# Row turns by halves in unit order, a down unit's low part in the activation buffer, and a reordered norm chain in a two-block hybrid model

## Chip, cores and metric

The kernel runs on one core of a Trainium2 chip. The metric is the device time of one execution in microseconds (us), the median of several runs. The core has five engines that work side by side, each through its own queue in order: PE (matrix products; PEld is its weight load), DVE and ACT (vector and activation work), POOL (vector work), and SP, which here only issues loads. They meet through semaphores; a wait at the head of a queue holds everything behind it on that engine.

## What is computed

Two residual blocks on x of 256 tokens x 1024 features, all in f32. The first is attention (8 heads, causal) beside a gated convolution, and a feed-forward; the second has depth 2, once with forgetting attention (16 heads), once with a state-space recurrence, each followed by a feed-forward. Feed-forwards are 2816 wide.

```python
# first block
h = rms_norm(x, norm1_g); q, k, v, u = split(h @ w_in)
attn = moba_attention(rope(rms_norm(q)), rope(rms_norm(k)), v)
conv = silu(layer_norm(depthwise_conv(glu(u + glu_b), 31 taps)))
x = x + concatenate([attn, conv]) @ w_out
h = rms_norm(x, norm2_g)
x = x + (silu(h @ w_gate) * (h @ w_up)) @ w_down
# second block, i = 0 (fox_mixer) and i = 1 (s5_mixer)
m = mixer(rmsnorm(x, mix_pre_gain[i]))
x = x + rmsnorm(m, mix_post_gain[i])
h = rmsnorm(x, ffn_pre_gain[i])
x = x + rmsnorm(swiglu(h, w_gate[i], w_up[i], w_down[i]), ffn_post_gain[i])
# fox_mixer: scores + cumulated log_sigmoid(f) differences, softmax, o * sigmoid(gate), o @ w_out
# s5_mixer: u = h @ w_in; complex recurrence per group; y = gelu(C x + d u)
#           y = y * sigmoid(y @ w_glu); return y @ w_out
```

## The kernel before

**Products and units.** Each f32 operand is split into a high part (rounded to the type that PE takes at speed) and a low part (the rest), and a product is made as three: high by high, high by low, low by high. Weights stream in *units* of 128 x 2048 f32 (1 MB), in one fixed order over all layers: `w_in`, o1 (first output projection, 4 units), f1 (gate and up, then down), fox (attention projection), o2, f2, s (`s_w_in`, then glu), o3, f3. For each unit SP loads into one of four raw slots `wraw` (`load_unit`, L385 to L393); ACT writes the high part (`split_high`, L404 to L412) into a ring `whi` of two, DVE subtracts and writes the low part (`split_low`, L414 to L418) into a ring `wlo` of two; PE uses them. Counting semaphores `hi_done`, `lo_done` and `unit_used` carry the state. Some units are *early*: their high part goes into a buffer of its own, named in a table by layer and unit, so that it needn't wait for the ring, and the low part into the raw slot itself (`wrawlow`) unless `early_low` names a place. The slot's next load waits accordingly:

```python
held = n in self.early and n not in self.early_low
return self.used if held else self.lo_done
```

**Order.** Each engine's program is written out by hand, one block each for PE, ACT, DVE, POOL and SP; what stands where in a block is the order on that engine. Activations stand with features on partitions as `actH` and `actL` (high and low), 8 pieces of 128 features (KT = 8) by two rows of 128 tokens (RT = 2).

**Row turns.** Ahead of f1 and of the attention projection (tag `fp`) the residual x is turned from tokens to features: PE transposes four pieces of one row at a time (`pe_row_turn`, L603 to L610), ACT makes the high parts (`act_row_turn`, L618), DVE the low ones (`dve_row_turn`, L625), counted by `act_ready`. The two rows share PSUM banks: a turn of row 1 waits for row 0's low parts of the same half. PE uses the result in `mm_first_rows` (L481 to L493), four k-steps each of L478 (high by high), L479 (low weights) and L480 (low activations), in the order row 0 with unit 0, row 1 with unit 0, row 0 with unit 1, row 1 with unit 1. Turns of row 1 are put between: its first half in the middle of the first of these four, its second half in the middle of the second. On DVE the order is written in `add_and_turn` (L2439) for both places.

**The norm chain.** The convolution's layer norm runs along the attention's end: channel sums on PE, centring on DVE (`cacc`, L2400), squares on ACT, their sum over channels on DVE (L2405), a column sum on PE (`second_sums`, L1625 to L1630), the copy out (L2407), the root on POOL (`pool_rstd`, L727 to L734), a diagonal matrix on DVE (`diag`, L2411), its spread on PE (`spread_norm`, L1634), and the normed rows (L2417) and their low parts (L2422), which o1's third and fourth unit use (L506). POOL's queue holds complex products for the recurrence's tables (`cmul`, L1230) ahead of the root.

**Preparation.** During f1, POOL and PE make the recurrence's tables in 16 blocks (`pool_prep`, `pe_prep`, L972 to L996), stored to DRAM and loaded back (`OTab`, ACT's queue; the T table into two pairs of raw slots, SP's queue).

**Block copies.** The attention projection comes out in eight blocks of 512 features; `block_out` (L2070 to L2085) on ACT evicts both rows of a block from PSUM, scaled by the row's root. Blocks 3 and 4 are the keys and queries (`ka`, `qa`) of heads 8 to 15; they come out while PE, ACT and DVE work on heads 0 to 7.

**Recurrence and tail.** After s_w_in PE transposes the mixer's input; ACT puts it into `Ur` (L2193) and PE transposes that (L1812) and multiplies with the table. `pe_ffn` ends each feed-forward with `mm_last_rows`: row 0's products of the last units first, then row 1's, so that row 0's norm can begin; `last_units` says for how many units.

## Time and profile before

| | |
|---|---|
| median of 3 runs | 1003.52 us (1003.16 to 1004.63) |
| the profiled execution | 1001.74 us, its span 1000.0 us |
| mean granted TensorE clock | 0.995 |
| PE busy | 965.2 us (97%) |
| DVE busy | 583.5 us (58%) |
| ACT busy | 506.6 us (51%) |
| POOL busy | 305.0 us (31%) |

The span is the time between the first and the last instruction of the profiled execution; its own device time is 1.7 us longer. PE is busy nearly throughout, so the rest of the time to be found lies in its pauses and in the ends of the program. A busy share is an average; a stage has its own.

### The profile page before, as it was taken

How to read it: one execution, taken by the hardware profiler on the slowest of the kernel's cores; microseconds unless marked ns; L12 is line 12 of the kernel's file. 1: busy time of each engine (PE TensorE's matmuls, PEld its weight loads, DVE VectorE, ACT ScalarE, POOL GpSimd, SP SyncE). 2: the span in 40 equal slices, each digit the busy share in tenths (PEclk: the TensorE clock that was granted, in tenths of full speed). 3: DMA queues.
4: the chain of work that ended last, by engine and by line, in shares of the span. 5: the costliest groups of instructions: out<-in, count | busy, mean ns of one | idle time of the engine just before them, and what ended most of it. 6: DMA issues, size and time to landing. Idle time of an engine off the chain costs nothing.

```text
span 1000.0 us, 14273 instructions
## 1 busy us (share of the span) xinstructions
PE 965.2 (97%) x5438; PEld 800.1 (80%) x5438; DVE 583.5 (58%) x641; ACT 506.6 (51%) x721; POOL 305.0 (31%) x331
## 2 busy tenths in 40 slices
PE   8999889999999999999999999999978999999997
PEld 6987667788788878788888888888868888888885
DVE  4899774454554555565765545447566764545444
ACT  6765555444443467445664454435256564444332
POOL 5770437877899316761020000000000020000000
PEclk9999999999999999999999999999989999999999
DMA  9842026677867656545356557555963455657541
GB/s 337 268 133 79 1 87 223 217 221 221 273 224 231 199 174 225 170 126 169 107 190 193 185 173 247 178 200 184 401 236 104 151 167 181 199 168 252 170 167 42
DMA packets 133827, 186.79 MB, mean 187 GB/s; under 512 B 5904, under 2 KB 104720, under 8 KB 133264
## 3 DMA queue, kind: packets, MB, share of 16 engines
q1 hardware_dynamic: 109632, 158.28, 48.7%
q10 hardware_dynamic: 24144, 27.81, 8.0%
q8 instruction: 35, 0.57, 0.2%
q14 instruction: 16, 0.13, 0.0%
HBM read 174.54 MB, written 15.73 MB: 190 GB/s over the span
## 4 chain that ended last, share of the span: by engine, by line
PE 79%; DVE 6%; DMA 5%; POOL 3%; ACT 3%; issue 3%; ACTq 0%; SPq 0%; POOLq 0%; DVEq 0%
PE ps L506 23%; PE ps L478 14%; PE ps L480 14%; PE ps L479 14%; DMA wraw<-in_s_w_glu 3%; DVE cacc L2320 2%; DMA O_dram<-ob 2%; PE ps L827 1%; PE ps L1040 1%; ACT whi L412 1%; PE ps L458 1%; PE ps L460 1%; PE ps L459 1%; PE ps L1059 1%; POOL otmp L972 1%
## 5 line engine op out<-in xcount | busy, mean ns | idle before, releaser
L418 DVE TENSOR_TENSOR wlo<-wraw,whi 128x2048 fp32r<-128x2048 f32 x129 | 307.2, 2383 | 308.0 <-ACT whi L412 308.0
L412 ACT ACTIVATE whi<-wraw 128x2048 fp32r<-128x2048 f32 x129 | 246.9, 1915 | 270.2 <-PE ps L480 162.3
L478 PE MATMUL ps<-whi,actH 128*128 128x512 f32 x640 | 257.9, 403 | 2.4 <-ACT qa L2079 1.5
L480 PE MATMUL ps<-whi,actL 128*128 128x512 f32 x640 | 250.2, 391 | 0.0
L479 PE MATMUL ps<-wlo,actH 128*128 128x512 f32 x640 | 249.4, 390 | 0.0
L478 PEld LDWEIGHTS ps<-whi,actH 128*128 128x128 f32 x640 | 120.3, 188 | 28.9 <-issue 2.3
L480 PEld LDWEIGHTS ps<-whi,actL 128*128 128x128 f32 x640 | 120.1, 188 | 26.2
L479 PEld LDWEIGHTS ps<-wlo,actH 128*128 128x128 f32 x640 | 120.5, 188 | 22.4
L744 POOL TENSOR_SCALAR ss<-ss 128x1 f32<-128x1 f32 x8 | 1.8, 220 | 439.4 <-ACT sg L714 439.3
L506 PE MATMUL ps<-whi,gH 128*128 128x512 f32 x256 | 80.6, 393 | 0.0
L506 PE MATMUL ps<-wlo,gH 128*128 128x512 f32 x256 | 79.6, 390 | 0.0
L506 PE MATMUL ps<-whi,gL 128*128 128x512 f32 x256 | 79.5, 389 | 0.0
L506 PEld LDWEIGHTS ps<-whi,gL 128*128 128x128 f32 x256 | 48.1, 188 | 10.1
L506 PEld LDWEIGHTS ps<-wlo,gH 128*128 128x128 f32 x256 | 48.1, 188 | 10.1
L506 PEld LDWEIGHTS ps<-whi,gH 128*128 128x128 f32 x256 | 47.4, 188 | 10.5 <-issue 1.2
L458 PE MATMUL ps<-actH,whi 128*128 128x256 f32 x160 | 45.6, 285 | 0.2 <-DVE wlo L418 0.2
L459 PE MATMUL ps<-actL,whi 128*128 128x256 f32 x160 | 45.3, 283 | 0.0
L460 PE MATMUL ps<-actH,wlo 128*128 128x256 f32 x160 | 45.3, 283 | 0.0
L865 ACT ACTIVATE gH<-ps 128x512 f32 (+1 forms) x33 | 19.8, 600 | 43.2 <-PE ps L827 43.2
L1090 ACT ACTIVATE p<-ps,nmax 128x128 f32<-128x128 f32 (+1 forms) x48 | 19.7, 416 | 37.3 <-DVE nmax L1109 37.3
L2320 DVE SCALAR_TENSOR_TENSOR cacc<-hpad,vectors,cacc 128x256 f32<-128x256 f32 x84 | 38.0, 528 | 0.0
L981 POOL TENSOR_TENSOR rtb<-rtb,otmp 128x512 f32<-128x512 f32 x16 | 34.3, 2142 | 1.3
(441 smaller groups left out, 1542.0 us busy)
## 6 DMA issues: line engine op xcount, KB each, us to landing
wraw<-in_ffn_w_gate SPq DMA_DIRECT2D x44, 512.0 KB, 4.0
wraw<-in_ffn_w_up SPq DMA_DIRECT2D x44, 512.0 KB, 5.0
wraw<-in_ffn_w_down SPq DMA_DIRECT2D x18, 1024.0 KB, 4.9
wraw<-in_fox_w_in SPq DMA_DIRECT2D x16, 1024.0 KB, 5.5
wraw<-in_w_gate SPq DMA_DIRECT2D x22, 512.0 KB, 4.0
wraw<-in_w_up SPq DMA_DIRECT2D x22, 512.0 KB, 5.0
wraw<-in_w_in SPq DMA_DIRECT2D x9, 1024.0 KB, 10.8
wraw<-in_w_down SPq DMA_DIRECT2D x9, 1024.0 KB, 5.0
```

The source lines that it names most:

```text
L412: act.activation(self.high_of(n0), self.wraw[:, n0 % RAW, :], ACT.Copy).then_inc(self.hi_done, 1)
L418: dve.tensor_tensor(self.low_of(n0), self.wraw[:, n0 % RAW, :], self.high_of(n0).bitcast(F32), ALU.subtract).then_inc(self.lo_done, 1)
L458: pe.matmul(out, wh, self.actH[:, k, :], start=(i == 0), stop=False)
L459: pe.matmul(out, wh, self.actL[:, k, :], start=False, stop=False)
L460: last = pe.matmul(out, wl, self.actH[:, k, :], start=False, stop=(i == KT - 1))
L478: pe.matmul(out, xh, wh, start=(ka == 0), stop=False)
L479: pe.matmul(out, xh, wl, start=False, stop=False)
L480: last = pe.matmul(out, xl, wh, start=False, stop=(ka == KT - 1))
L506: last = pe.matmul(self.ps[:, base + 2 * r + c, :], x, w[c], start=st, stop=sp_)
L865: act.activation(self.g_tiles(self.gH, f, f_step), self.ps[:, self.turn_bank(f0, at_end), :].rearrange("p (a b) -> p a b", a=2), ACT.Copy)\
L981: pool.tensor_tensor(r, r, t[:, :, 0:T, :], ALU.add).then_inc(done, 1)
L2320: i = dve.scalar_tensor_tensor(m.cacc[:, j, :], src, w, m.cacc[:, j, :], ALU.mult, ALU.add)
```

## The change

It has seven parts. (1) The row turns of f1 and `fp` go by halves: on ACT and DVE row 0's first half, row 1's first half, row 0's second half, row 1's second half; the split of the second unit stands between the first half of either row on ACT, and ahead of the second halves on DVE; `turn_count` gives the counts. (2) Three more units have buffers of their own: o1's third in `qt1`'s room, f3's last down unit in `d`; and f2's last down unit, which had one, writes its low part into `actL`'s room. (3) The norm chain: centring ahead of the attention's turned rows on DVE, unit 12's splits earlier on both engines, PE's column sum inside o1's first unit, POOL's root between the products and the sums of its last complex product, four power tables later on ACT. (4) The second preparation block's first half goes ahead of f1's root on POOL. (5) Row 1 of blocks 3 and 4 is evicted by DVE, and block 4 goes ahead of head 5's exponentials. (6) f3 ends by rows over two units. (7) The load of `OTab` goes ahead of a small spread copy on ACT.

On SP, around the end of f2 and the start of the recurrence (waits in brackets: `unit_used` is PE's use, `lo_done` DVE's low split), before:

```order
L393 DMA wraw<-in_ffn_w_down 128x2x1024 [waits lo_done] x9
L393 DMA wraw<-in_s_w_in 128x8x256 [waits lo_done] x3
L393 DMA wraw<-in_s_w_in 128x8x256 [waits unit_used]
L393 DMA wraw<-in_s_w_glu 128x8x256 [waits lo_done] x2
L400 DMA wraw<-T_dram 128x4x1024 [waits lo_done,t_expanded]
L400 DMA wraw<-T_dram 128x4x1024 [waits lo_done]
```

and now:

```order
L395 DMA wraw<-in_ffn_w_down 128x2x1024 [waits lo_done] x9
L395 DMA wraw<-in_s_w_in 128x8x256 [waits lo_done] x4
L395 DMA wraw<-in_s_w_glu 128x8x256 [waits lo_done] x2
L402 DMA wraw<-T_dram 128x4x1024 [waits lo_done,t_expanded]
L402 DMA wraw<-T_dram 128x4x1024 [waits lo_done]
```

The order is the same; the fourth `s_w_in` load waits for a low split instead of for PE's use of the unit, and what stands behind it on SP comes with it.

On DVE, in the norm chain ahead of o1 (`cacc` holds the convolution, `csq` its squares, `ss` and `rs` sums and roots), before:

```order
L2394 TENSOR_TENSOR nat<-ps,rinv 128x512 x2
L692 TENSOR_TENSOR actL<-ps,actH 128x256 x2
L2400 SCALAR_TENSOR_TENSOR cacc<-ps,cacc 128x1024
L692 TENSOR_TENSOR actL<-ps,actH 128x256 x2
L2405 TENSOR_REDUCE csum<-csq 128x256
L2407 COPY ss<-ps 128x2
L2411 TENSOR_SCALAR diag<-ident,rs 128x128 x2
L418 TENSOR_TENSOR wlo<-wraw,whi 128x2048
L2417 TENSOR_TENSOR cacc<-cacc,ps 128x512 x2
L2422 TENSOR_TENSOR actL<-csq,actH 128x256 x2
```

and now:

```order
L2428 TENSOR_TENSOR nat<-ps,rinv 128x512 x2
L2434 SCALAR_TENSOR_TENSOR cacc<-ps,cacc 128x1024
L702 TENSOR_TENSOR actL<-ps,actH 128x256 x4
L2440 TENSOR_REDUCE csum<-csq 128x256
L420 TENSOR_TENSOR wrawlow<-wraw,early_qt 128x2048
L2443 COPY ss<-ps 128x2
L2447 TENSOR_SCALAR diag<-ident,rs 128x128 x2
L2452 TENSOR_TENSOR cacc<-cacc,ps 128x512 x2
L2457 TENSOR_TENSOR actL<-csq,actH 128x256 x2
```

The centring moved ahead of the four low parts, and the unit's split from behind the diagonal to ahead of the copy of the sums.

On DVE, in the row turn of f1 (`x_res` the residual, then low parts and splits; the turn of `fp` reads alike), before:

```order
L2436 TENSOR_TENSOR x_res<-x_res,ps 128x512 x2
L625 SCALAR_TENSOR_TENSOR actL<-ps,vectors,actH 128x128 x4
L2436 TENSOR_TENSOR x_res<-x_res,ps 128x512 x2
L625 SCALAR_TENSOR_TENSOR actL<-ps,vectors,actH 128x128 x8
L418 TENSOR_TENSOR wrawlow<-wraw,early_nat 128x2048
L625 SCALAR_TENSOR_TENSOR actL<-ps,vectors,actH 128x128 x4
L418 TENSOR_TENSOR wlo<-wraw,whi 128x2048 x2
```

and now:

```order
L2471 TENSOR_TENSOR x_res<-x_res,ps 128x512 x2
L635 SCALAR_TENSOR_TENSOR actL<-ps,vectors,actH 128x128 x4
L2471 TENSOR_TENSOR x_res<-x_res,ps 128x512 x2
L635 SCALAR_TENSOR_TENSOR actL<-ps,vectors,actH 128x128 x4
L420 TENSOR_TENSOR wrawlow<-wraw,early_nat 128x2048
L635 SCALAR_TENSOR_TENSOR actL<-ps,vectors,actH 128x128 x8
L420 TENSOR_TENSOR wlo<-wraw,whi 128x2048 x2
```

Row 0's second half, four low parts, moved from ahead of row 1's first half to behind the split.

The diff, cut to its core:

```diff
-            ("b", R0 + 57344), ("d", self.where["Uall"]))}
+            ("b", R0 + 57344), ("d", self.where["Uall"]), ("qt", self.where["qt1"]),
+            ("act", self.where["actL"]))}
-                             ("f2.down", FT // 2 - 1, "d"), ("s", 0, "a"),
-                             ("o3", 2, "c"), ("o3", 3, "d"), ("f3.up", 0, "a"), ("f3.up", 1, "b")):
+                             ("f2.down", FT // 2 - 1, "d"), ("s", 0, "a"), ("o1", 2, "qt"),
+                             ("o3", 2, "c"), ("o3", 3, "d"), ("f3.up", 0, "a"), ("f3.up", 1, "b"),
+                             ("f3.down", FT // 2 - 1, "d")):
-        self.early_low = {f["s"]: early["b"]}
+        self.early_low = {f["s"]: early["b"], f["f2.down"] + FT // 2 - 1: early["act"]}
...
                 middle()
+            if late and (k, r) == (1, 0):
+                late()
         last.then_inc(self.used, 1)
...
+    def turn_count(self, st, r, kt):
+        if st in ("f1", "fp"):
+            return 8 * (kt // 4) + 4 * r + kt % 4
+        return KT * r + kt
     def row_spot(self, banks, r, kt):
...
         if r > 0:
-            pe.wait_ge(*self.past(st + "_act_ready", 4 * part + 4))
+            pe.wait_ge(*self.past(st + "_act_ready", self.turn_count(st, 0, 4 * part + 3) + 1))
         for kt in range(4 * part, 4 * part + 4):
...
             if kt % 4 >= 2:
-                act.wait_ge(*self.past(st + "_act_ready", KT * r + kt - 1))
+                act.wait_ge(*self.past(st + "_act_ready", self.turn_count(st, r, kt - 2) + 1))
         for kt in kts:
-            dve.wait_ge(*self.past(st + "_high_ready", KT * r + kt + 1))
+            dve.wait_ge(*self.past(st + "_high_ready", self.turn_count(st, r, kt) + 1))
...
     c.step(pool.tensor_tensor(t2, xi, yr, ALU.mult))
+    if between:
+        between()
     c.wait()
...
     z = [m.small[n][:].unsqueeze(2).to_broadcast([P, NG, T]) for n in ("zr", "zi")]
-    cmul(c, pool, (m.ZR[:], m.ZI[:]), (m.AR[:, :, 0:T], m.AI[:, :, 0:T]), z, (m.atmp[:], m.atmp2[:]))
+    cmul(c, pool, (m.ZR[:], m.ZI[:]), (m.AR[:, :, 0:T], m.AI[:, :, 0:T]), z, (m.atmp[:], m.atmp2[:]),
+         lambda: m.pool_rstd(pool, "ln", AW, "ln_head_sums", 2))
     pool.memset(m.zero1[:], 0.0).then_inc(m.sem("input_powers"), 1)
...
     return range(done(h), done(h + 1))
+FOX_OUT = (2, 4, 6, 7, 8, 10, 12, 14)
+SHARED_BLOCKS = (3, 4)
...
             m.pool_prep(pool, 0)
+            pool.wait_ge(*m.past("f1_act_ready", 12))
+            m.pool_prep(pool, 1, parts=(0,))
             m.pool_rstd(pool, "f1", D, "f1_squares", out=m.rx)
-            m.pool_prep(pool, 1)
+            m.pool_prep(pool, 1, parts=(1,))
             with pool.Fori(0, NBLK // 2 - 1) as it:
...
             ao = (("ao_act_ready", 1),)
-            m.mm_k_pair(pe, n, 4, m.actH, m.actL, 0, KT, ao)
-            second_sums()
+            m.mm_k_pair(pe, n, 4, m.actH, m.actL, 0, KT, ao, late=second_sums)
...
-                    pe.wait_ge(*m.past("fox_out", 6 + i // 4))
+                    pe.wait_ge(*m.past("fox_out", FOX_OUT[2 + i // 8]))
+                    if i > 0:
+                        pe.wait_ge(*m.past("fox_out_d", i // 8))
                 if i == 22:
...
                            lambda: f3_turn(0, 0), lambda: f3_turn(0, 1))
-            m.pe_ffn(pe, "f3", f3_turn)
+            m.pe_ffn(pe, "f3", f3_turn, last_units=2)
...
                     power_tables(h - 3, h - 2)
+            act.wait_ge(*m.past("a1_scores", H1))
+            m.split_high(act, 12)
             m.act_turn(act, "ao", (0, 1, 2), n=4)
             act.activation(m.nmax[:, 0, 0:1], m.halfpi[:], ACT.Silu)
-            m.split_high(act, 12)
-            act.wait_ge(*m.past("input_powers", 1))
-            power_tables(4, 8)
             act.wait_ge(*m.past("ln_sq_sum", 1))
...
                 m.split_high(act, 13 + half)
-            m.act_row_turn(act, "f1", ROWS_LOW, 0, range(KT), N2)
+            act.wait_ge(*m.past("input_powers", 1))
+            power_tables(4, 8)
+            m.act_row_turn(act, "f1", ROWS_LOW, 0, range(4), N2)
             m.split_high(act, 15)
-            m.act_row_turn(act, "f1", ROWS_LOW, 1, range(KT), N2)
+            m.act_row_turn(act, "f1", ROWS_LOW, 1, range(4), N2)
+            for r in range(RT):
+                m.act_row_turn(act, "f1", ROWS_LOW, r, range(4, KT), N2)
             m.split_high(act, 16)
...
                 half = i // 3 if i < 6 else i - 6
-                for r in range(RT):
+                for r in range(1 if i in SHARED_BLOCKS else RT):
                     b, rx = ps[:, banks[r], :], m.rx[:, r:r + 1]
...
                     for r in range(RT):
-                        act.wait_ge(*m.past("fox_out", 2 * i + r + 1))
+                        if i in SHARED_BLOCKS:
+                            act.wait_ge(*(m.past("fox_out_d", i - 2) if r else m.past("fox_out", FOX_OUT[i])))
+                        else:
+                            act.wait_ge(*m.past("fox_out", FOX_OUT[i] - 1 + r))
                         act.activation(m.sq2[:, r, :].rearrange("p (h d) -> p h d", d=HD),
...
             for h in range(16):
+                if h == 5:
+                    block_out(4, (6, 7))
                 m.act_attention(act, "a2", h, m.p2, rsum, nmax, (0, 1))
                 for j in units_done(h):
-                    if j % 2 == 1:
+                    if j == 9:
+                        block_squares(4)
+                    elif j % 2 == 1:
                         block_out(j // 2, (6, 7) if h < 8 else (4, 5))
...
             m.split_high(act, n + 2)
-            m.act_spread(act, "s", 4)
             act.wait_ge(m.used, n + 1)
             act.dma_start(m.OTab[:], m.Od).then_inc(sem("o_in"), 16)
-            for i in range(1, 3):
-                m.split_high(act, n + 2 + i)
-            m.split_high(act, n + 5)
+            m.act_spread(act, "s", 4)
+            for i in (3, 4, 5):
+                m.split_high(act, n + i)
             for h in range(2):
...
-            m.dve_turn(dve, "ao", (0, 1, 2), n=4, between={2: centred})
+            centred()
+            m.dve_turn(dve, "ao", (0, 1, 2), n=4)
             dve.wait_ge(*m.past("ln_sq", 1))
+            m.split_low(dve, 12)
             dve.wait_ge(*m.past("ln_second", 1))
...
                    .then_inc(sem("ln_diag"), 1)
-            m.split_low(dve, 12)
             dve.wait_ge(*m.past("ln_spread", 1))
...
                 residual(st, base, out, used, 1)
-                m.dve_row_turn(dve, st, banks, 0, range(4, KT), gain)
                 m.dve_row_turn(dve, st, banks, 1, range(4), gain)
                 m.split_low(dve, second_unit)
+                m.dve_row_turn(dve, st, banks, 0, range(4, KT), gain)
                 m.dve_row_turn(dve, st, banks, 1, range(4, KT), gain)
...
+            def block_out_second(i):
+                t, h0 = (m.ka, m.qa)[i % 3], 8
+                dve.wait_ge(m.used, n + 2 * i + 2)
+                dve.tensor_scalar(t[:, 1, h0:h0 + 8, 0:HD], ps[:, 7, :].rearrange("p (h d) -> p h d", d=HD),
+                                  m.rx[:, 1:2], None, ALU.mult).then_inc(sem("fox_out_d"), 1)
             def others(h):
+                if h == 2:
+                    block_out_second(3)
                 if h == 3:
...
             second = False
-            m.dve_attention(dve, "a2", (0, 8), m.pt2, nmax, (0, 1), (2, 3), others)
+            m.dve_attention(dve, "a2", (0, 8), m.pt2, nmax, (0, 1), (2, 3), others,
+                            lambda h: block_out_second(4) if h == 5 else None)
             half_out(0, (4, 5), "half_out")
```

## Rows read from the trace of the kernel before

**Rows 1.** PE's waits: us in all, times, longest.

```profile
PE ps L1812 <- ACT Ur L2193: 5.2, 1, 5.2
...
PE ps L478 <- issue: 3.2, 2, 1.7
...
PE ps L1860 <- issue: 2.3, 1, 2.3
...
PE ps L996 <- POOL ob L986: 1.2, 2, 1.0
```

**Rows 2.** timeline 106-132: start, us, instruction, [idle before, releaser].

```profile
113.50 1.22 DVE L2400 SCALAR_TENSOR_TENSOR cacc<-ps,cacc 128x1024 f32<-128x1024 f32 x1
...
118.81 1.28 POOL L1230 TENSOR_TENSOR ZR<-ZR,atmp 128x512 f32<-128x512 f32 x1
...
121.87 0.72 POOL L734 TENSOR_TENSOR rs<-rs,mhalf 128x2 f32<-128x2 f32 x1
...
123.03 2.29 DVE L418 TENSOR_TENSOR wlo<-wraw,whi 128x2048 fp32r<-128x2048 f32 x1
123.17 0.70 PE L1634 MATMUL ps<-diag,ones 128*128 128x256 f32 x2 [0.73 <-DVE diag L2411]
...
128.01 0.70 PE L506 MATMUL ps<-whi,actH 128*128 128x512 f32 x2 [1.37 <-DVE actL L2422]
```

**Rows 3.** timeline 132 to 182 us, the row turn of f1.

```profile
142.22 1.90 ACT L412 ACTIVATE early_nat<-wraw 128x2048 fp32r<-128x2048 f32 x1
...
144.41 0.61 DVE L625 SCALAR_TENSOR_TENSOR actL<-ps,vectors,actH 128x128 fp32r<-128x128 f32 x2 [1.70 <-ACT actH L618]
...
144.86 0.48 PE L478 MATMUL ps<-early_gain,actH 128*128 128x512 f32 x1 [1.57 <-issue]
...
145.78 2.28 DVE L418 TENSOR_TENSOR wrawlow<-wraw,early_nat 128x2048 fp32r<-128x2048 f32 x1
...
148.21 0.47 PE L478 MATMUL ps<-early_nat,actH 128*128 128x512 f32 x1
```

**Rows 4.** timeline 395-428 us, PE and ACT, forgetting attention.

```profile
405.99 0.50 PE L478 MATMUL ps<-whi,actH 128*128 128x512 f32 x1 [0.74 <-ACT ka L2079]
...
423.84 0.50 PE L478 MATMUL ps<-whi,actH 128*128 128x512 f32 x1 [1.50 <-ACT qa L2079]
...
422.52 1.26 ACT L2079 ACTIVATE qa<-ps,rx 128x512 f32<-128x512 f32 x2
```

**Rows 5.** timelines, 655 to 770 us, the recurrence's input.

```profile
669.34 23.71 SPq L393 DMA_DIRECT2D wraw<-in_s_w_in  x4
...
684.51 2.28 DVE L418 TENSOR_TENSOR wlo<-wraw,whi 128x2048 fp32r<-128x2048 f32 x1
...
721.38 1.97 PE L1803 MATMUL ps<-ident,nat 128*128 128x128 f32 x16 [0.70 <-DVE nat L2593]
...
726.10 1.91 ACT L412 ACTIVATE whi<-wraw 128x2048 fp32r<-128x2048 f32 x1 [9.16 <-DMA wraw<-in_s_w_glu]
...
728.55 3.68 PE L1812 MATMUL ps<-ident,Ur 128*128 128x128 f32 x16 [5.20 <-ACT Ur L2193]
```

**Rows 6.** windows: busy PE, PEld, DVE, ACT, POOL; clock, DMA, GB/s.

```profile
727.00:734.00 7.00, 5.45 (x52) 4.99 (x56) 3.67 (x3) 3.17 (x5) 0.00 (x0) 0.51 0.62 225
```

**Rows 7.** DMA queues, 698-706: packets, MB, share (q1 SP's, q10 ACT's).

```profile
q10 hardware_dynamic: 96, 3.15, 91.8%
q1 hardware_dynamic: 97, 0.10, 3.6%
```

**Rows 8.** timelines, ends of f2 and f3, ACT and DVE.

```profile
692.69 0.69 ACT L714 ACTIVATE prod<-ps,rx 128x512 f32<-128x512 f32 x1 [1.05 <-PE ps L506]
...
694.47 1.42 DVE L777 SCALAR_TENSOR_TENSOR x_res<-nat,rs,x_res 128x512 f32<-128x512 f32 x2 [0.22 <-POOL rs L751]
...
993.21 0.69 ACT L714 ACTIVATE prod<-ps,rx 128x512 f32<-128x512 f32 x1 [0.42 <-PE ps L506]
...
996.05 1.42 DVE L777 SCALAR_TENSOR_TENSOR x_res<-nat,rs,x_res 128x512 f32<-128x512 f32 x2
```

More of the change, by code:

```diff
@@ L507, in mm_down, with mm_k_pair @@
         return last
-    def mm_k_pair(self, pe, n0, base, xh, xl, k0, kn, waits=(), step=1, middle=None, row_one=None):
+    def mm_k_pair(self, pe, n0, base, xh, xl, k0, kn, waits=(), step=1, middle=None, late=None, row_one=None):
         pe.wait_ge(self.lo_done, n0 + 1)
@@ L956, in dve_ffn, with pool_prep @@
                 self.dve_gated_low(dve, st, FP - 1, at_end=True)
-    def pool_prep(self, pool, b0, it=0, step=0):
+    def pool_prep(self, pool, b0, it=0, step=0, parts=(0, 1)):
         b = b0 + step * it
@@ L1099, in act_probs_turned, with dve_attention @@
         act.activation(pt[:, g % 2, :], self.ps[:, tb[g % 2], 0:384], ACT.Copy).then_inc(self.sem(st + "_pt"), 1)
-    def dve_attention(self, dve, st, heads, pt, nmax, sb, tb, between=None):
+    def dve_attention(self, dve, st, heads, pt, nmax, sb, tb, between=None, after_max=None):
         h0, h1 = heads
@@ L1110, in dve_attention @@
                        .then_inc(self.sem(st + "_max"), 1)
+                if after_max:
+                    after_max(h)
             if h > h0 and pt is not None:
@@ L1218, in pool_constants, with cmul @@
     return c
-def cmul(c, pool, out, x, y, tmp):
+def cmul(c, pool, out, x, y, tmp, between=None):
     (orr, oi), (xr, xi), (yr, yi) = out, x, y
@@ L2054, in forget_high @@
                 act.activation(m.wfH[:], m.wf[:], ACT.Copy).then_inc(sem("wf_high"), 1)
-            m.act_row_turn(act, "fp", ROWS_HIGH, 0, range(KT), MIXPRE)
+            m.act_row_turn(act, "fp", ROWS_HIGH, 0, range(4), MIXPRE)
             m.split_high(act, first["fox"] + 1)
-            m.act_row_turn(act, "fp", ROWS_HIGH, 1, range(KT), MIXPRE)
+            m.act_row_turn(act, "fp", ROWS_HIGH, 1, range(4), MIXPRE)
+            for r in range(RT):
+                m.act_row_turn(act, "fp", ROWS_HIGH, r, range(4, KT), MIXPRE)
             forget_high()
```

37 lines of the change are left out of this document (19 added, 18 removed).

## The prediction

> **What bounds the kernel now.** I read the matrix engine's waits first, since only an idle stretch of that engine, or one behind its last product, can be given back. The longest is 5.2 us ahead of sixteen transposes of `Ur` (L1812); two pauses of together 3.2 us stand ahead of the first products of a feed-forward and of the attention projection (L478, "issue"); the preparation's transposes (L996) cost 1.2 us, and one pause of 2.3 us has no releaser [rows 1]. Then the timeline around each: the norm chain ahead of the first output projection (two pauses, 0.73 and 1.37 us) [rows 2], the row turns [rows 3], the forgetting attention (0.74 and 1.50 us) [rows 4], the recurrence's input [rows 5], and the tail [rows 8]. Weight splits on ACT and DVE (about 1.9 and 2.3 us each) fill the queues in which these steps stand. Everything else of the change lies beside a busy matrix engine and counts nothing.
>
> **The recurrence's input: 7.8 us.** The last down unit of the second feed-forward keeps its low part in its raw slot, so SP may fill that slot only after PE has used the unit. SP's four issues of `s_w_in` reach from 669.34 over 23.71 us, to 693.05, and the two `glu` loads queue behind [rows 5]. ACT's split of the second of these waits 9.16 us for its data, until 726.10; behind it in ACT's queue stand the copies of `Ur`, and so PE starts L1812 at 728.55, 5.20 us late [rows 5]. Why so late: from 698 to 706 the ACT queue's table moved 96 packets, 3.15 MB, and SP's queue 97 packets, 0.10 MB [rows 7]. Packets alternate one for one, and SP's are small, so a load that meets a table crawls.
>
> The Trainium skill ("DMA: Bandwidth & Descriptors", section "Queues, rings and completion order") says that each engine takes turns between queues at packet granularity; the 96 against 97 packets agree. By that rule the change could hurt as well, since the second table now starts sooner and could slow the T table's load.
>
> After the change the slot is free when the low part has been subtracted into `actL`. That split is third from last in a run of DVE splits whose last one ends at 684.51 + 2.28 = 686.8 [rows 5]; two pitches of 2.2 earlier it is 682.4. So the three loads issue at about 682.4, 684.6 and 686.8 instead of at 693 and after, and an uncrowded megabyte needs about 3 us at the table's rate (3.15 MB in 8 us is 0.39 MB/us) [rows 7]. They land by about 695, ahead of the table. ACT can then split as soon as its ring place is free (the third `s` unit used, about 720.5, an estimate from the transposes behind it at 721.38), ends at 722.5, and copies `Ur` by 723.6. PE ends the transposes ahead at 721.38 + 1.97 = 723.35 and goes on at 723.4: **5.1 us**. I also count the clock: from 727 to 734 it was 0.51, the 1.2 GHz level, after PE had stood idle for 5.2 us, and PE was busy for 5.45 us of it [rows 6]. The same sixteen transposes take 1.97 at full clock and 3.68 there [rows 5]. Without the pause the work needs half: **2.7 us**. Bounds: 5.1 alone to 8.5. What is late next: the T table's second half, issued after the low split of the second `glu` unit, now about 726.4 (722.5 and two splits of DVE) and so earlier than before too; I count nothing for it. The OTab load that is put ahead of the small spread copy costs ACT only its issue.
>
> **The norm chain: 2.2 us.** Before, DVE makes the diagonal, then a 2.29 us split, then the normed rows; POOL takes the root only after both halves of a complex product (1.28 us each), at 121.87 + 0.72. PE waits for the diagonal until 123.17 (0.73) and for the first normed low part until 128.01 (1.37) [rows 2]. After: centring (1.22) goes ahead of the four low parts. It starts some 1.4 before its old 113.50, the time of the two low parts that now stand behind it, and the first low part, with PE's projection, comes about 0.45 late (estimates, as are the next times). The sum of squares comes at about 117.7, PE's column sums move up by six products (1.4 us) to 118.1, and the unit-12 split (2.3) now stands ahead of the copy out, which lands at 120.2. But POOL takes the root at once instead of behind 2.6 us of subtraction: 121.2. The diagonal is there at 121.8, PE wants it at 122.6: no wait. The normed rows follow at 123.1 instead of behind the split, and the first low part is ready at about 125.6. PE, 0.45 late and then without the first pause, ends its unit at about 125.75, where it had the first low part only at 128.01: 2.25 less. Bounds: 1.3 (the split meeting POOL's products, 0.9 more) to 2.6. ACT's unit-12 split fills its idle 3 us, into `qt1`'s room; the four power tables move behind the units' splits and push the first preparation back; what PE waits for there is in the next part but one.
>
> The Trainium skill ("SBUF — State Buffer", section "Who interferes with whom") says that a DVE operation with two SBUF inputs and a GpSimd operation that reads SBUF block each other. That speaks against the new place of the split beside POOL's products; no row here isolates it, and by it the lower bound holds.
>
> **The row turns: a loss of 0.9 us, twice.** Both places turn x by halves into four parts: row 0 low half, row 1 low half, row 0 high, row 1 high. Before, row 1's low half came after a split of 1.90 on ACT (142.22), and PE paused 1.57 until 144.86 [rows 3]. Now it comes before, and that pause goes. But PE turns row 1's high half in the middle of row 1's first unit, and that turn waits for all of row 0's low parts, count 12 in the new order. DVE now makes those last four after the split of 2.28. Sum: row 1's low half done at 143.6, split to 145.85, two pairs of low parts at the pitch of before (144.41 to the split at 145.78, about 1.4) to 147.3. PE, which no longer pauses at 143.3, gets to that turn after six products at 144.5 and stands until 147.3, **2.8 us instead of 1.57 + 0.3**; then four transposes (0.35) and six products (1.4): the second unit starts at 149.1 instead of 148.21 [rows 3]. Nothing queued behind on PE can fill it, for the queue is in order. The attention projection has the same steps and the same pause of before (3.2 in two) [rows 1]. Together -1.8; bounds -3.0 (each stall a little longer) to +3.2 (both old pauses gone, no new one).
>
> **The preparation: 0.5 us.** Half of the second block goes ahead of POOL's root. The third block waits for a store and not for the second, so the pieces moved are not what PE waits for; but PE comes 0.9 later while the store comes 0.35 later, so of the pause of 1.0 (1.2 in all) [rows 1] half goes. Bounds 0 to 1.2.
>
> **The block copies: 1.6 us.** Two of the blocks are evicted by ACT in two pieces (1.26 for both, 422.52) with PE waiting 0.74 and 1.50 [rows 4]. DVE takes the second piece, so PE waits for one piece (half of 1.26, 0.63): some 0.55 off the first. The second also goes ahead of the attention's exponentials, so its piece starts when the unit is done, about when PE's wait begins (423.84 - 1.50 = 422.34): some 0.45 of the wait stays, 1.05 goes. DVE waits for the unit there; behind it in DVE's queue stand a split, which has no data before ACT's own, and the copy of the turned probabilities. Bounds 1.0 to 2.0.
>
> **The last rows: 1.05 us.** With the rows of two units, row 0 ends twelve products earlier, and its normalisation is out of DVE's and POOL's way when row 1's last square comes. The second feed-forward already does it: from that square's start (692.69) to the last sums (694.47) 1.78; in the third, 993.21 to 996.05, 2.84 [rows 8]. The difference is 1.06. Its unit in a buffer of its own changes nothing. Bounds 0.8 to 1.1.
>
> **Sum.** 7.8 + 2.2 - 1.8 + 0.5 + 1.6 + 1.05 = 11.35. The profiled execution took 1001.74 (span 1000.0), so the same run would be 990.4; the median of the runs, 1003.52, is 1.8 higher, and gives **992.2**.
>
> **Rivals.**
> 1. *The wait goes, the clock's part doesn't come, or a pause without releaser (2.3 us [rows 1], amid small products) comes sooner as PE runs faster there*: 2.7 less, 994.9. For it: the recurrence is a chain of small steps on three engines. Against: the transposes and products slowed by the clock stand in that chain.
> 2. *The row turns gain*: both pauses go and the turn finds its parts ready, +5.0 more: 987.2. Against: DVE's order, split ahead of four low parts.
> 3. *Slower: the new pauses cost the clock.* Two stalls of 2.8 us lie between pauses like those of 1.57 and 2.3 [rows 1, 3] and the one of 5.2 after which the clock fell. At a clock of 0.51 [rows 6] a stretch loses about half of its length, 3.4 us of 7; two of them give 992.2 + 6.8 = 999.0, still faster. It decides against the change when the two together lose more than the sum below and the 2 us of a measurement, 11.35 + 2 = 13.35, that is from about 14 us of half clock behind each pause; at 16 us each, 2 x 16 x 0.49 = 15.7, it gives **1007.9**. No stretch of that length is in the trace of before; its one is 7 us long. The Trainium skill ("TensorE: Matmul & The Clock Gate", "What's actually happening") says that the idle state is the throttled one and activity releases it; the row's fall after a 5.2 us pause agrees, and so do pauses of 1.57 and 2.3 that left it up.
> 4. *The load isn't the gate*: ACT's split of the `glu` unit is held by something else, so only the other terms remain: 1000.0. Against: the row names the load.
>
> **How the numbers follow.** Forecast 0.66 (990 to 994.5); rival 1 0.15; rival 2 0.06; rival 3 0.07, of which 0.02 on the slower side; rival 4 0.04; the rest, 0.02, is slower by causes not seen. The range takes the bounds of the large terms (S 5.1 to 8.5, row turns -3.0 to +3.2) and reaches into rivals 1 and 2: 988.2 to 996.2. About 0.2%, 2 us, is what a measurement can tell from no change. Faster 0.94 (all but half of rival 4 and the slower parts), same 0.02, slower 0.04.
>
> **What would show it.** The split of the second `glu` unit at about 10 us before where it stood against PE's features, no pause at the transposes of `Ur`, no stretch of 1.2 GHz there; the norm chain's two pauses gone; a new pause of 2.5 to 3 us ahead of a transpose of `x_res` in both row turns; row 0's last sums 2.7 us earlier. It would be wrong if the tables' loads still meet the `glu` loads, or if row 1's high turn doesn't wait.

## The result and the profile after

The changed kernel takes 996.22 us, the median of six runs (995.74 to 999.03), beside 1004.01 for the kernel before; the ratio is 0.9927 with an interval of 0.9914 to 0.9941. It is faster, as forecast, but by 7.8 us and not by 11.35, and the time lies at the very edge of the range, just outside. Its profiled execution took 997.24 us with a span of 995.4; PE is busy for 966.9 us of it. I read the waits of PE first, since the prediction's terms are waits. Columns as in [rows 1]:

```profile
PE ps L619 <- DVE actL L635: 5.7, 2, 2.9
...
PE ps L1883 <- issue: 2.6, 1, 2.6
...
PE ps L598 <- DVE actL L702: 1.0, 1, 1.0
...
PE ps L1656 <- DVE diag L2447: 0.7, 1, 0.7
...
PE ps L480 <- ACT qa L2107: 0.6, 1, 0.6
...
PE ps L480 <- ACT ka L2107: 0.3, 1, 0.3
```

The 5.2 us ahead of `Ur`'s transposes and the 3.2 ahead of the first products are gone [rows 1]. In their place stand two pauses of 2.9 ahead of row 1's second transposes (L619), as forecast; they are the two of the row turns, in f1 and in the attention projection. One of the norm chain's pauses is still there (0.7, the diagonal), and a new one of 1.0 (0.5 before) ahead of the last transposes of `nat`. The block copies' waits fell from 0.74 and 1.50 [rows 4] to 0.28 and 0.57.

**The recurrence's input**, timeline of SP, ACT and PE:

```profile
687.82 2.57 SPq L395 DMA_DIRECT2D wraw<-in_s_w_glu  x2
...
718.21 1.92 ACT L414 ACTIVATE whi<-wraw 128x2048 fp32r<-128x2048 f32 x1 [3.62 <-PE ps L462]
723.96 1.92 ACT L414 ACTIVATE whi<-wraw 128x2048 fp32r<-128x2048 f32 x1 [3.84 <-PE ps L462]
...
724.57 1.97 PE L1826 MATMUL ps<-ident,nat 128*128 128x128 f32 x16 [0.70 <-DVE nat L2638]
726.54 1.94 PE L1835 MATMUL ps<-ident,Ur 128*128 128x128 f32 x16
```

The two `glu` loads are issued at 687.82, within 2.57 us, and ACT's splits now wait for PE's use of a ring place (L462), not for data. PE has no pause ahead of `Ur`, and the sixteen transposes take 1.94 us, where they took 3.68 at the lower clock level [rows 5].

**The clock.** Windows (columns as in [rows 6]; the last three columns are granted clock, DMA share, GB/s) of the changed kernel, and the first of them in the first profile of the kernel before:

```profile
107.00:114.00 7.00, 6.34 (x28) 5.72 (x27) 4.90 (x12) 3.80 (x8) 3.04 (x10) 0.51 0.02 4
148.00:154.00 6.00, 4.57 (x22) 3.88 (x23) 2.87 (x9) 4.31 (x8) 3.38 (x3) 1.00 0.21 46
356.00:360.00 4.00, 3.13 (x10) 2.74 (x11) 1.98 (x7) 2.12 (x8) 0.00 (x0) 0.57 0.00 0
727.00:734.00 7.00, 6.60 (x146) 5.62 (x148) 5.60 (x7) 3.24 (x7) 0.00 (x0) 1.00 0.46 155
752.00:760.00 8.00, 5.00 (x31) 4.73 (x32) 3.35 (x9) 3.42 (x10) 0.00 (x0) 0.79 0.24 94
```

```profile
107.00:114.00 7.00, 5.51 (x35) 4.53 (x35) 5.66 (x14) 2.76 (x10) 3.38 (x11) 1.00 0.01 4
```

The stretch at half clock from 727 to 734 [rows 6] is gone. But the clock is at its 1.2 GHz level in three places where the first profile had full clock: from 107 to 114 (at the attention's end; PE paused 0.7 just ahead of it and 0.7 once more inside it), from 356 to 360 (behind the second pause of 2.9), and around 756 (behind the pause without releaser, 2.6, and one of 0.7). Whether these belong to the change was the question for the experiments.

**The row turn of f1**, DVE and PE:

```profile
145.63 2.28 DVE L420 TENSOR_TENSOR wrawlow<-wraw,early_nat 128x2048 fp32r<-128x2048 f32 x1
147.83 0.60 DVE L635 SCALAR_TENSOR_TENSOR actL<-ps,vectors,actH 128x128 fp32r<-128x128 f32 x2
...
148.67 0.61 DVE L635 SCALAR_TENSOR_TENSOR actL<-ps,vectors,actH 128x128 fp32r<-128x128 f32 x2 [0.24 <-ACT actH L628]
...
149.43 0.63 PE L619 MATMUL ps<-ident,x_res 128*128 128x128 f32 x4 [2.85 <-DVE actL L635]
```

Row 0's last four low parts come behind the split, and PE stands for 2.85 us until they are done: the wait that the prediction worked out, to a tenth.

**The norm chain**, DVE, POOL and PE:

```profile
122.44 0.15 DVE L2443 COPY ss<-ps 128x2 f32<-128x2 f32 x1
123.71 2.55 DVE L2447 TENSOR_SCALAR diag<-ident,rs 128x128 f32<-128x128 f32 x2 [1.12 <-POOL rs L744]
...
122.95 0.72 POOL L744 TENSOR_TENSOR rs<-rs,mhalf 128x2 f32<-128x2 f32 x1
123.65 1.29 POOL L1246 TENSOR_TENSOR ZR<-ZR,atmp 128x512 f32<-128x512 f32 x1
124.89 1.28 POOL L1247 TENSOR_TENSOR ZI<-ZI,atmp 128x512 f32<-128x512 f32 x1
...
126.31 0.70 PE L1656 MATMUL ps<-diag,ones 128*128 128x256 f32 x2 [0.73 <-DVE diag L2447]
```

The root no longer waits for POOL's sums, but now the sums start just behind it, at 123.65, and DVE's two small operations for the diagonal, started at 123.71, last 2.55 us, until the second sum is done. In the kernel before the same two took 0.48:

```profile
122.63 0.48 DVE L2411 TENSOR_SCALAR diag<-ident,rs 128x128 f32<-128x128 f32 x2 [2.87 <-POOL rs L734]
```

**The last rows**: from the last square's start, 989.64, to the last sums, 991.42, it is 1.78 us, where f3 took 2.84 before [rows 8].

```profile
989.64 0.69 ACT L724 ACTIVATE prod<-ps,rx 128x512 f32<-128x512 f32 x1 [0.58 <-PE ps L508]
...
991.42 1.42 DVE L787 SCALAR_TENSOR_TENSOR x_res<-nat,rs,x_res 128x512 f32<-128x512 f32 x2 [0.22 <-POOL rs L761]
```

### The profile page after: what moved, and what is told of

Its sections match the earlier page's. It is cut to its first block, busy times and chain, and to the rows that moved or that the text cites. A ratio compares the mean times of both kernels' runs of the same rounds, so it can differ in the third digit from the quotient of the medians.

```text
span 995.4 us, 14273 instructions
## 1 busy us (share of the span) xinstructions
PE 966.9 (97%) x5438; PEld 803.5 (81%) x5438; DVE 586.6 (59%) x643; ACT 505.2 (51%) x719; POOL 308.5 (31%) x331
## 4 chain that ended last, share of the span: by engine, by line
PE 85%; DVE 7%; DMA 3%; ACT 2%; issue 2%; POOL 1%; POOLq 0%; ACTq 0%; DVEq 0%
PE ps L508 24%; PE ps L480 15%; PE ps L482 14%; PE ps L481 14%; DVE cacc L2354 2%; PE ps L460 2%; PE ps L462 2%; PE ps L461 2%; DMA wraw<-in_w_in 2%; PE ps L1052 1%; PE ps L837 1%; PE ps L1071 1%; DMA O_dram<-ob 1%; PE ps L619 1%; PE ps L1157 1%
## 5 line engine op out<-in xcount | busy, mean ns | idle before, releaser
L420 DVE TENSOR_TENSOR wlo<-wraw,whi 128x2048 fp32r<-128x2048 f32 x127 | 303.1, 2388 | 298.2 <-ACT whi L414 298.2
L414 ACT ACTIVATE whi<-wraw 128x2048 fp32r<-128x2048 f32 x127 | 243.1, 1915 | 259.0 <-PE ps L482 159.5
L508 PE MATMUL ps<-whi,gH 128*128 128x512 f32 x248 | 77.8, 393 | 0.0
L508 PE MATMUL ps<-wlo,gH 128*128 128x512 f32 x248 | 76.8, 390 | 0.0
L508 PE MATMUL ps<-whi,gL 128*128 128x512 f32 x248 | 76.7, 389 | 0.0
L462 PE MATMUL ps<-actH,wlo 128*128 128x256 f32 x160 | 45.3, 283 | 0.0
L982 POOL TENSOR_TENSOR otmp<-G,Bri 128x512 f32 (+1 forms) x16 | 35.4, 2210 | 0.0
```

What stands on the lines that cost most here:

```text
L414: act.activation(self.high_of(n0), self.wraw[:, n0 % RAW, :], ACT.Copy).then_inc(self.hi_done, 1)
L420: dve.tensor_tensor(self.low_of(n0), self.wraw[:, n0 % RAW, :], self.high_of(n0).bitcast(F32), ALU.subtract).then_inc(self.lo_done, 1)
L462: last = pe.matmul(out, wl, self.actH[:, k, :], start=False, stop=(i == KT - 1))
L508: last = pe.matmul(self.ps[:, base + 2 * r + c, :], x, w[c], start=st, stop=sp_)
L982: return pool.tensor_tensor(out, f[:, g, :].unsqueeze(3).to_broadcast([P, GB, n, SC]), w[:, g, :].unsqueeze(2).to_broadcast([P, GB, n, SC] ...
```

## The experiments

**The slot alone.** The kernel before with only this:

```diff
+            ("act", self.where["actL"]))}
-        self.early_low = {f["s"]: early["b"]}
+        self.early_low = {f["s"]: early["b"], f["f2.down"] + FT // 2 - 1: early["act"]}
```

> The kernel before with one thing of the change alone: the low part of the second feed-forward's last down unit goes into actL's room, so that its raw slot comes free at the low split. Theory: this is the whole gain at the recurrence's input, the wait of 5.2 and the half clock behind it: 1004.0 - 7.8 = 996.2 us, all else as before. Rival 1: a wait goes, but the clock falls elsewhere in the recurrence, as in after near 757 us, 1.2 to 2.7 less of a gain: 997.4 to 998.9. Rival 2: it needs the OTab load's new place: 1002 or more.

Measured: 996.27 us (0.9924, interval 0.991 to 0.9937). One buffer's address is worth 7.3 us, nearly as much as the whole change. Its trace, laid beside a second profile of the kernel before (below) from the start of the recurrence's stage on, has PE 7.8 us earlier behind the transposes of `Ur` and 6.2 earlier behind the pause without releaser: the wait and the half clock go, and some 1.6 comes back there (that pause is 2.3 instead of 1.7, and the clock falls behind it). The window of the clock and the pause in its trace:

```profile
727.00:734.00 7.00, 6.60 (x173) 5.23 (x162) 5.57 (x8) 3.75 (x8) 0.13 (x1) 1.00 0.72 274
```

```profile
752.36 0.42 PE L1861 MATMUL ps<-OTab,X 128*32 128x128 f32 x5 [2.32 <-issue]
```

That this loss belongs to the freed slot isn't shown: the first profile of the kernel before has the same pause at 2.3 [rows 1] with full clock behind it, and turns_only, whose slot is as before, has a half-clock stretch behind its own of 1.9. The clock fell behind the pause in five of the ten profiles with the slot freed.

**The row turns, out and in.** In one kernel the turns of the changed kernel go back to the order of before; in another the kernel before gets them alone. The edit's core, as undone:

```diff
-                m.split_low(dve, second_unit)
                 m.dve_row_turn(dve, st, banks, 0, range(4, KT), gain)
+                m.dve_row_turn(dve, st, banks, 1, range(4), gain)
+                m.split_low(dve, second_unit)
                 m.dve_row_turn(dve, st, banks, 1, range(4, KT), gain)
```

> The changed kernel with the row turns of f1 and of the attention projection in the order of before (turn_count, ACT's and DVE's order). Theory: the new order's pauses cost more than they save (the trace of after: -1.64 + 2.91 at f1, -1.79 + 2.93 at the projection, 2.4 together), and the clock that falls behind the second of them costs about 1.2 more: 996.2 - 3.6 = 992.6 us, two pauses of some 1.6 back ahead of L480's products, none ahead of the transposes of x_res, and no stretch of 1.2 GHz near 357 us. Rival 1: the fall of the clock has nothing to do with the pause: 993.8, with a half-clock stretch still there. Rival 2: the turns by halves gain somewhere else: 996.2 or more.

> The kernel before with the turns by halves alone (turn_count, the orders on ACT and DVE). Theory: a loss, two pauses of 2.9 ahead of row 1's second transposes instead of two of 1.6 (2.4 in all), and a clock that falls behind at least one of them (1.2): 1003.5 + 3.6 = 1007.1 us. Rival 1: the pauses alone, 1005.9. Rival 2: the loss is one of the changed kernel's other parts, and the turns alone are no slower: 1003.5 or less.

Measured: 992.66 us without them (0.9891, 0.9875 to 0.9906), and 1008.68 with them alone (1.0048, 1.0034 to 1.0062). So the turns by halves are a loss of 3.6 us in the changed kernel and of 4.8 in the kernel before (1003.86 beside it). The second's time is 1.6 more than I expected, and its trace shows most of that: there the clock falls behind both pauses, not behind one, and the fall had cost 1.2 in the changed kernel.

```profile
148.00:154.00 6.00, 5.72 (x21) 4.83 (x22) 2.65 (x6) 4.38 (x6) 0.00 (x0) 0.72 0.15 45
358.00:364.00 6.00, 5.14 (x18) 4.18 (x19) 2.03 (x7) 4.49 (x12) 1.11 (x4) 0.72 0.16 28
```

The granted clock over these windows of that kernel is 0.72; in the changed kernel's profile the first place had 1.00 behind the same pause.

**The halves, with the split moved behind.** On DVE row 0's second low parts go ahead of the split:

```diff
-                m.split_low(dve, second_unit)
                 m.dve_row_turn(dve, st, banks, 0, range(4, KT), gain)
+                m.split_low(dve, second_unit)
```

> The changed kernel, row turns by halves kept, but on DVE row 0's second four low parts stand ahead of the split instead of behind it. Theory: the pause of 2.9 ahead of row 1's second transposes is the split of 2.28 that stands ahead of those low parts; with the two swapped some 0.8 of it stays, and some 0.5 comes ahead of the second unit's low products: 1.6 less at either place, and the clock no longer falls behind the second: 996.2 - 3.2 - 1.2 = 991.8 us. Rival 1: only the pauses go: 993.0. Rival 2: the wait just moves on to the second unit's low part, which is now later by two pairs of low parts: 995 or more.

Measured: 991.5 us (0.9878, 0.9863 to 0.9894). PE's pauses at both places, in its timeline:

```profile
148.21 0.63 PE L619 MATMUL ps<-ident,x_res 128*128 128x128 f32 x4 [0.64 <-DVE actL L635]
...
352.94 0.63 PE L619 MATMUL ps<-ident,x_res 128*128 128x128 f32 x4 [0.66 <-DVE actL L635]
```

0.65 each instead of 2.85, and no fall of the clock behind them. So halves as such are no loss; one split ahead of four small operations was. The time is 1.2 under turns_back, the two intervals overlap, and so a gain of the halves isn't shown.

**The split's high part ahead of the turn.** The old order, but ACT makes the second unit's high part ahead of the turn, where in turns_back it idles for 2.6 us:

```diff
-            m.act_row_turn(act, "f1", ROWS_LOW, 0, range(KT), N2)
             m.split_high(act, 15)
+            m.act_row_turn(act, "f1", ROWS_LOW, 0, range(KT), N2)
```

(and alike for the attention projection)

> turns_back with one more move: ACT makes the second unit's high part ahead of the row turn's pieces, in the 5 us in which it idles, instead of between the rows. Theory: row 1's first pieces no longer stand behind a split of 1.9, so the pauses of 1.6 shrink to about 0.3 each: 2.6 less than turns_back, about 990.0. Rival: ACT comes late to row 0's first pieces, since splits and power tables stand ahead of it, and the pause only moves ahead of f1's first product: 991.5 to 992.6.

Measured: 990.47 us (0.9866, 0.9851 to 0.9881). The two pauses, 3.2 in the profile with the old order, have left one of 0.28, at the second place:

```profile
350.66 0.47 PE L480 MATMUL ps<-early_gain,actH 128*128 128x512 f32 x1 [0.28 <-issue]
```

It leaves less of a pause than the halves with the split behind (0.65 at each place). The times of the two repairs, 990.47 and 991.5, can't be told apart.

**POOL's sums behind the diagonal.** One more wait in the changed kernel:

```diff
-         lambda: m.pool_rstd(pool, "ln", AW, "ln_head_sums", 2))
+         lambda: (m.pool_rstd(pool, "ln", AW, "ln_head_sums", 2), pool.wait_ge(*m.past("ln_diag", 2))))
```

> The changed kernel with one more wait on POOL: the two sums of its complex product come after DVE's diagonal. Theory: the diagonal's two operations took 2.55 us in after and 0.48 in before because POOL's sums (1.29 and 1.28) run beside them; without that the diagonal is ready before PE wants it, and the pause of 0.73 ahead of the spread goes: 995.5 us, the two operations back at about 0.5. Rival: the two operations are slow for another reason: 2.5 still, 996.2. Rival 2: the sums then slow the normed rows instead, whose 1.29 grow to 2.5 and more, and PE waits 1 us or more ahead of the first of L508's products with early_qt: 996.5 to 997.5.

Measured: 997.53 us (0.9936, 0.9923 to 0.995), 1.3 slower than the changed kernel in the median and not faster. The mechanism was right and the time was not. DVE and POOL there, and two windows:

```profile
124.17 0.48 DVE L2447 TENSOR_SCALAR diag<-ident,rs 128x128 f32<-128x128 f32 x2 [1.12 <-POOL rs L744]
...
124.73 1.29 POOL L1246 TENSOR_TENSOR ZR<-ZR,atmp 128x512 f32<-128x512 f32 x1 [0.59 <-DVE diag L2447]
```

```profile
148.00:154.00 6.00, 5.11 (x18) 4.28 (x19) 2.50 (x7) 4.12 (x8) 3.35 (x3) 0.72 0.08 6
356.00:362.00 6.00, 4.54 (x16) 3.84 (x17) 2.50 (x9) 3.72 (x10) 0.53 (x2) 0.72 0.02 2
```

The diagonal takes 0.48 again, the pause of 0.73 is gone and PE wins 0.9 at the spread (0.5 late ahead of it, beside the changed kernel, and 0.4 early at it). But in this profile the clock fell behind the first row turn's pause too, and from there PE goes from 0.5 earlier to 1.0 later: 1.6. The mean granted clock of its five timed runs was 0.990 to 0.992, that of four of the changed kernel's six 0.993 or 0.994; so the clock was lower in most of the timed runs as well, though where it fell in them isn't shown.

**Both repairs, and the centring back between the low parts.** early_turns with POOL's wait and

```diff
-            centred()
-            m.dve_turn(dve, "ao", (0, 1, 2), n=4)
+            m.dve_turn(dve, "ao", (0, 1, 2), n=4, between={2: centred})
```

> early_turns with two changes to the norm chain: POOL's sums behind the diagonal, and the centring back between the second and the third low part on DVE. Theory: both pauses they cause (0.73 ahead of the spread, 0.5 of the 1.0 ahead of the last transposes of nat) go, and no other takes their place: 990.5 - 1.2 = 989.3 us. Rival: the centring's later start gives the diagonal's wait back: 990.0. Rival 2: the clock falls at one more place as it did in pool_waits: 990.5 or more.

Measured: 988.79 us (0.9861, 0.9845 to 0.9876), with neither pause of the chain left among PE's waits. The median is 1.7 below early_turns, a difference inside the intervals; the trace has PE win 1.4 across the chain.

**The norm chain taken back.** turns_back with the chain, unit 12 and the power tables as before:

> turns_back with the norm chain, unit 12 and the four power tables as before too. Theory: where the clock falls near 108 us PE comes later to the chain, and of the chain's two pauses of before (0.73 and 1.37) only 0.63 is left, so that the new chain, whose centring costs 0.5 at the transposes of nat and whose diagonal waits 0.73 behind POOL's sums, gains nothing: 992.7 - 0.4 = 992.3 us, within 0.5 of turns_back. Rival 1: the new chain is worth what the two first profiles show, 0.75: 993.4. Rival 2: it is worth the 2.25 of the prediction: 994.9.

Measured: 994.26 us (0.9905, 0.989 to 0.992). Against turns_back (0.9891, 0.9875 to 0.9906) the intervals overlap, so the times can't tell 0 from 2, though they lean to a gain by the new chain: three of these four runs (992.84 to 995.03) are above all four of turns_back (992.46 to 993.34). The trace can in part: PE is 0.6 us *earlier* behind the old chain than behind the new one, and loses 1.1 again in the preparation that follows (unit 12 and the power tables stand there as before too). Together that is a gain of half a us by the new chain, between two profiles that both have the half-clock stretch near 107. What the new chain is worth in the timed runs is open; that it is not 2.25 at its own place is shown for these two executions.

**The kernel before, once more.**

> The kernel before once more, for its profile. Theory: the clock's fall near 108 us, which the profile of before does not have and those of the changed kernel and of every experiment so far have, is no part of the change: it is there in this execution too, which then takes about 1004 us, 2.2 more than the 1001.74 of the first. Rival: no fall near 108, and 1001.7: then the change brings it.

Measured: 1002.85 us, span 1001.1, where the first profile had 1001.74 and 1000.0. Windows and one PE row of this second profile:

```profile
104.00:107.00 3.00, 2.29 (x15) 1.57 (x15) 3.00 (x10) 1.77 (x6) 0.00 (x0) 1.00 0.00 0
107.00:114.00 7.00, 6.00 (x28) 5.51 (x27) 5.11 (x12) 2.21 (x7) 2.83 (x10) 0.57 0.01 4
```

```profile
129.40 0.70 PE L506 MATMUL ps<-whi,actH 128*128 128x512 f32 x2 [0.63 <-DVE actL L2422]
```

The same code runs from 107 to 114 at 0.57, with no change to it: the stretch belongs to the kernel before and was missing in the one execution that the prediction read. That execution was not a typical one: of the 27 timed runs of the kernel before beside the experiments none took less than 1002.52 us, and their mean granted clock was 0.989 to 0.993, beside 1001.74 and 0.995. And the stretch changes the norm chain. PE loses 2.5 us over it and comes 3.1 later to o1's first product, its pause at the diagonal is gone, and the one at the first low part is 0.63 instead of 1.37 [rows 2]. So 1.5 of the 2.1 us that the chain's term was to win had been there only in an execution with full clock. Behind the chain PE is 1.4 later, so the smaller pauses have given back 1.7; the total came out 1.1 longer and not 2.2.

**Products without use in the pauses near 108.**

```diff
+                    if i == 3 * H1 - 3:
+                        m.keep_warm(pe, 6, 3)
+                    if i == 3 * H1 - 1:
+                        m.keep_warm(pe, 4, 4)
```

(`keep_warm` makes small products whose result nobody reads; early_norm_warm has only the second pair of lines, warm_both has both)

> early_norm, and PE makes four products without use (128x512 bf16, into a free PSUM bank) in the pause of 1.0 ahead of the last head's transposes near 108 us. Theory: the clock falls to the 1.2 GHz level there because of PE's two pauses (0.7 and 1.0) and the waiting around them; with the second filled it stays up, and the 2.2 us that the stretch from 107 to 114 costs are saved: 987.1 us. Rival: the first pause alone, or the low load of the products before, lets it fall: 989.3, with the stretch still there.

> early_norm_warm with three such products also in the pause of 0.7 ahead of the transposes before. Theory: with one pause filled the clock stayed up in the profiled execution but perhaps not in each; with both filled it stays up in all: 987.3 us. Rival: one is enough, and the three products only take PE's time or none: 988.1.

Measured: 988.13 us (0.9846, 0.9833 to 0.986) and 984.92 (0.9809, 0.9796 to 0.9823). Windows of the first, and PE in the second:

```profile
107.00:114.00 7.00, 6.57 (x42) 5.04 (x42) 5.66 (x14) 4.97 (x11) 2.56 (x9) 1.00 0.02 4
```

```profile
105.98 0.81 PE L567 MATMUL ps<-identb 128*128 128x512 bf16 x3
106.86 0.55 PE L1060 MATMUL ps<-ident,p 128*128 128x128 f32 x3
107.24 0.78 PE L1069 MATMUL ps<-vn,pt 128*128 128x64 f32 x6
107.86 1.03 PE L567 MATMUL ps<-identb 128*128 128x512 bf16 x4
```

With one pause filled the profile has full clock from 107 to 114, and PE, laid beside early_norm's profile, wins 2.1 us there; yet the median fell by only 0.7, against 2.2 expected; that misses. The profiled run was the fastest of the five (986.85, mean granted clock 0.999); the other four (987.4 to 988.41) had 0.996 to 0.998, so the clock stayed up in the one that was profiled and less so in them. With both filled the median fell by 3.2 more, all five runs have 0.998 or 0.999, and four of them lie between 984.88 and 984.93, where every other kernel's runs spread over 0.9 to 3.3 us. Part of the 3.2 is not the clock: the pauses without releaser in the recurrence, 1.9 and 0.9 in the first kernel's profile, are one of 0.8 in the second's. How the 3.2 divides is open. This version is faster than both kernels: 1.9% under the kernel before, about 11 us under the changed one.

## Why the prediction was off

I laid the starts of PE's products in the changed kernel beside those in the second profile of the kernel before; the difference at each stage's end, less that at its start, is the stage's term (us, negative is a gain).

| part | predicted | traces |
|---|---|---|
| norm chain | -2.2 | +0.6 |
| row turns, pauses | +1.8 | +2.4 |
| clock behind the second row turn | 0 | +1.2 |
| preparation | -0.5 | -1.1 |
| block copies | -1.6 | -1.5 |
| recurrence's input, with its clock | -7.8 | -7.8 |
| pause without releaser and clock behind it | 0 | +1.8 |
| last rows | -1.05 | -1.0 |

They add up to -5.4, and the spans differ by 995.4 - 1001.1 = -5.7; the rest is from the start of the program. The medians differ by 7.8: the execution profiled of the changed kernel was 1.0 above its median and that of the kernel before 1.2 below, so the rows together show some 2 us less gain than the timed runs, and in which of them it is missing can't be said. The preparation moves by itself: between slot_only and the second profile of the kernel before, where it is the same code, it differs by 0.7.

By times the miss divides otherwise. The slot alone gave 7.3 of the 7.8 forecast for it, the turns cost 3.6 and not 1.8, and if the parts add up, 4.1 is left for the chain, the preparation, the copies and the last rows, of 5.35 forecast. So half of the miss of 3.6 lies in the row turns. That they lose is clear of the intervals in both kernels; that they lose more than 1.8 is clear in the kernel before (4.8, 3.4 to 6.2).

- **The norm chain is a step that failed**, by 2.8 us in the traces (by times what it is worth is open), in three ways. First, its price came from the one execution whose clock stayed up: in the other profile of the same kernel PE waits 0.63 and not 2.1. Its bounds, 1.3 to 2.6, priced one meeting of DVE and POOL (0.9 for the split) and no loss. Second, "The diagonal is there at 121.8, PE wants it at 122.6: no wait" took DVE's two operations about as long as before (0.48), with POOL's sums just put beside them; they took 2.55 and PE waited 0.73. The prediction did think of DVE and POOL in each other's way, for the split, and looked at the wrong operation. Third, the sum was too large by 0.6 even so: two pauses of 2.1 less a start 0.45 late can't give 2.25.
- **The row turns are the other step that failed**, and the one that the timed runs show: 3.6 us where the sum had 1.8. They were right in sign, place and length of the stall (2.8 forecast, 2.85 measured). The loss of the pauses was 1.2 a place and not 0.9: 2.85 less 1.57 is 1.28, and the sum set 0.3 more beside the old pause, which no row shows. The sum put the clock behind the new pauses at nothing. Rival 3's mechanism, the clock falling behind a new pause, came at the second place: 1.2 us, not the 3.4 of a stretch of 7. It had been set against the forecast as an alternative with a chance of 0.07, where it was a cost inside it.
- **The recurrence's input** held to the tenth in the traces, wait and half clock: rival 4 falls with slot_only. What rival 1 named, a loss at the pause without releaser, stands beside it in the table: 1.8 came back there, 0.9 of it that pause (1.7 to 2.6) and the rest the clock behind it. But the pause is 2.3 in the first profile of the kernel before, so its 0.9 is in part a matter of the execution, and by times the slot lost only 0.5 of its 7.8. Whether the change brings this loss stays open.
- **The block copies and the last rows** were right within 0.1 us each. The preparation's 0.6 beside the forecast is no more than it moves by itself.
- **The range** had the large terms' bounds, but its high end left out losses that come together: a chain that gains little, clock behind the pauses, and rival 1. In the traces all three did.

The Trainium skill ("SBUF — State Buffer", section "Who interferes with whom") says that `tensor_scalar` can enter modes in which DVE takes the port pair that it shares with GpSimd, and that the one that issues first has the pair for its whole instruction while the other waits. The trace agrees: POOL's first sum starts at 123.65, the diagonal's TENSOR_SCALAR at 123.71 lasts until the second has ended (126.17), and takes 0.48 where POOL waits. I had cited the sentence on operations with two inputs from the same section and not this one.

## What to carry to other kernels

A slot that comes free one wait too late shows up far away: look at what the load that is late had queued behind, and whether a low-cost buffer lets the slot go sooner; here one address gave 7.3 us, where the seven parts together gave 7.8. When an order is changed, look at each small operation that others wait for and ask which long one now stands ahead of it on its queue (the 2.28 us split) or beside it on a neighbour's (POOL's sums). Take a second profile of the kernel before where pauses near a half-clock stretch are part of the price: two executions of one code had pauses of 2.1 and 0.63 in the same chain.

## What was not expected of the hardware

Two executions of the same program differ in where the clock falls: at 107 to 114 us 1.00 in one profile of the kernel before and 0.57 in the other, with the same two pauses there (0.7 and 1.0), and behind pauses of 2.9 it fell at five of six places (both of turns_only, both of pool_waits, one of two in the changed kernel). With seven small products in the two pauses near 107, the times of four of five runs agreed within 0.05 us.

The pause without releaser has a companion in the traces. In all twelve profiles that have one of 1.7 to 2.6 us ahead of L1860 (L1883 in the changed kernel), a 16 KB packet of an instruction queue starts within 0.6 us of the pause's start, and PE goes on 2.3 to 2.5 us behind the packet's start; in the thirteenth, warm_both, there is no such pause at that place. Other packets of this queue pass without a pause. In the changed kernel the pause is from 751.72 to 754.31, and the packet starts at 751.94; DMA queues from 751.8 to 753.2:

```profile
q8 instruction: 1, 0.02, 4.5%
```

That PE waits for its instructions there is likely by this and not shown: no run moves the packet alone.
